# Hybrid attention, state-space and expert block: bias transfers on another queue, a norm folded into PSUM reads, small steps rescheduled

**Profile.** The page is one execution under the profiler, slowest core; times in us unless marked ns, Lnnn a source line. Parts: engine busy times, 40 slices in busy tenths (PEclk is TensorE's granted clock), DMA queues, the critical chain, the costliest instruction groups (busy, mean ns, idle before and its releaser), DMA issues.

```text
span 1488.6 us, 18614 instructions
## 1 busy us (share of the span) xinstructions
PE 1438.9 (97%) x7575; PEld 828.8 (56%) x7575; DVE 591.8 (40%) x1137; ACT 405.7 (27%) x601; POOL 123.0 (8%) x74
## 2 busy tenths in 40 slices
PE   6999899989899999999999999999999999999998
PEld 6898777867688875444444434444434444433443
DVE  6667677677767674111121121121211211211111
ACT  5765556554544442010100100101101101101010
POOL 5111411111111220000000000000000000000000
PEclk9999899999999999999999999999999999999999
DMA  7455344555365869999999999999999999999996
GB/s 249 139 178 179 124 132 145 177 157 162 113 217 179 304 236 383 418 428 428 428 428 429 429 428 430 427 428 429 428 428 428 428 429 429 428 428 427 428 429 289
DMA packets 72657, 491.48 MB, mean 330 GB/s; under 512 B 5168, under 2 KB 7344, under 8 KB 48032
## 3 DMA queue, kind: packets, MB, share of 16 engines
q1 hardware_dynamic: 69360, 487.24, 81.2%
q10 hardware_dynamic: 2736, 3.15, 0.8%
q0 software_dynamic: 512, 0.43, 0.1%
HBM read 489.72 MB, written 1.07 MB: 330 GB/s over the span
## 4 chain that ended last, share of the span: by engine, by line
PE 79%; DMA 9%; DVE 8%; issue 2%; ACT 2%; DVEq 0%; SPq 0%; ACTq 0%
PE ps L1906 26%; PE ps L1944 12%; PE ps L1572 7%; PE ps L1573 7%; PE ps L1574 7%; PE ps L1834 7%; DMA regions<-in_w_gate 6%; PE ps L1886 4%; PE ps L1559 3%; DMA regions<-in_w_up 3%; DVE splits L1014 2%; DVE regions L1145 1%; PE ps L1781 1%; PE ps L1914 1%; PE ps L1937 1%
## 5 line engine op out<-in xcount | busy, mean ns | idle before, releaser
L1906 PE MATMUL ps<-regions,sig 128*64 128x512 f32 x2048 | 463.4, 594 | 4.9 <-DMA regions<-in_w_gate 4.6
L1906 PEld LDWEIGHTS ps<-regions,sig 128*64 128x64 f32 x2048 | 141.8, 137 | 277.6 <-issue 259.2
L1944 PE MATMUL ps<-regions,tmp 128*64 128x512 f32 x1024 | 225.1, 592 | 0.0
L1572 PE MATMUL ps<-splits,regions_r 128*128 128x512 f32 x512 | 209.1, 408 | 4.2 <-issue 2.3
L1573 PE MATMUL ps<-splits,regions_r 128*128 128x512 f32 x512 | 203.2, 397 | 0.0
L1574 PE MATMUL ps<-splits,regions_r 128*128 128x512 f32 x512 | 203.2, 397 | 0.0
L701 ACT ACTIVATE splits<-halves 128x1024 fp32r<-128x1024 f32 x152 | 159.7, 1057 | 114.9 <-PE ps L1574 109.1
L1014 DVE TENSOR_TENSOR splits<-halves,splits 128x1024 fp32r<-128x1024 f32 x114 | 144.5, 1272 | 50.3 <-ACT splits L701 49.2
L887 ACT ACTIVATE work<-work 128x512 f32<-128x512 f32 x32 | 20.1, 629 | 475.8 <-DVE work L1499 475.8
L1944 PEld LDWEIGHTS ps<-regions,tmp 128*64 128x64 f32 x1024 | 71.7, 137 | 131.9 <-issue 129.5
L1834 PEld LDWEIGHTS ps<-craw,regions 128*128 128x128 f32 x1024 | 119.2, 192 | 25.6 <-issue 25.2
(11 more groups left out here) (296 smaller groups left out, 1224.7 us busy)
## 6 DMA issues: line engine op xcount, KB each, us to landing
regions<-in_w_gate SPq DMA_DIRECT2D x64, 2048.0 KB, 30.1
regions<-in_w_up SPq DMA_DIRECT2D x64, 2048.0 KB, 28.4
regions<-in_w_down SPq DMA_DIRECT2D x64, 2048.0 KB, 31.2
halves<-in_w_in SPq DMA_DIRECT2D x48, 1024.0 KB, 5.2
halves<-in_w_br_b SPq DMA_DIRECT2D x8, 1024.0 KB, 5.1
halves<-in_w_mem_kv SPq DMA_DIRECT2D x8, 1024.0 KB, 5.0
halves<-in_w_br_a SPq DMA_DIRECT2D x4, 1024.0 KB, 5.5
halves<-in_w_br_c SPq DMA_DIRECT2D x4, 1024.0 KB, 6.1
```

Source lines behind the costliest of these rows:

```text
L1572: pe.matmul(out, lhs[0], rhs[0], start=start, stop=False, skip_group_check=True)
L1906: last = pe.matmul(ps[64 * h:64 * h + 64, bank, :], xgT[:, 4 * k + c], eslots[slot][:, c, h * NB:(h + 1) * NB], start=(k == 0 and c == 0), ...
L1944: last = pe.matmul(ps[64 * h:64 * h + 64, D_BANK, :], actT[:, c, 64 * k:64 * k + 64], eslots[slot][:, c, h * NB:(h + 1) * NB], start=False ...
```

**Old kernel.**

- time, median of 3: 1488.98 us (1487.62 to 1491.7)
- the profiled execution's own time: 1490.34 us
- its span: 1488.6 us
- busy: PE, PEld: 1438.9 us (97%), 828.8 us (56%)
- busy: DVE, ACT, POOL: 591.8 us (40%), 405.7 us (27%), 123.0 us (8%)
- read from HBM: 489.72 MB, 330 GB/s over the span
- mean granted TensorE clock: 0.991

**Reference program.**

```python
h = rms_norm(x, norm_mix)                              # x (1, 256, 1024)
proj = h @ w_in                                        # q, k, v, z, xbc, dt, q_x, three gates
y_a = chunk_attention(q_a, k_a, v_a, ..., rel_bias)    # 16 heads of 64, chunks of 64, q/k norm by head
y_b = mamba2_branch(z, xbc, dt_raw, ...)               # 32 heads of 64, state 128, 4 groups
# memory attention, 4 heads of 256, 256 memory tokens
kv = rms_norm(mem, mem_gain) @ w_mem_kv                # k is then normed by head, v is not
y_c = memory_attention(q_x, kv, x_q_gain, x_k_gain)
merged = sum(sigmoid(gate_i) * (y_i @ w_br_i))
x = x + merged @ w_out
x = x + moe_ffn(rms_norm(x, norm_ffn), ...)            # top 4 of 32 experts, each three 1024 x 1024 matrices
```

**Modification.** The first four transfers of the relative bias are issued by SyncE ahead of the loads of the second `z` block, where ScalarE issued them behind the first `spread` step. The memory is transposed and projected without its norm; the norm's factor, one per memory token, is applied as ScalarE copies the projected keys and values from PSUM. The decay step, the head norms, the memory's squares, the head pairs of the attention (`scores2` to `values2`), the memory heads and the cuts of the experts' bias go to other quarters of the list. The squares of the head norms get a buffer of their own place (`craw`), and the memory keys are now normed ahead of the memory queries.

```diff
@@ schedule() @@
-    at(8, "decay")
+    at(z0 + 6, "decay")
...
-    norm_of_heads("q", z0 + 14, z0 + 19)
-    norm_of_heads("k", z0 + 21, z0 + 26, (z0 + 28, z0 + 30))
-    norm_of_heads("qx", first("ga", 0) + 1, first("ga", 0) + 6)
-    norm_of_heads("kx", first("mv", 0) + 1, first("mv", 0) + 5, (first("mv", 0) + 6, first("mv", 0) + 6))
+    norm_of_heads("q", (z0 + 15, z0 + 18), (z0 + 17, z0 + 19), z0 + 22)
+    norm_of_heads("k", (z0 + 21, z0 + 24), (z0 + 23, z0 + 25), z0 + 26, (z0 + 27, z0 + 30))
+    mv = first("mv", 0)
+    norm_of_heads("kx", (mv + 1, mv + 3), (mv + 2, mv + 4), mv + 5, (mv + 6, mv + 7))
+    norm_of_heads("qx", (mv + 5, mv + 7), (mv + 6, mv + 8), mv + 9)
...
-        at(first("mv", 0) + 2 + part, "headT", "qx", part)
-        at(first("mv", 0) + 7 + part, "headT", "kx", part)
-
-    w0 = first("bb", 0)
-    for p in range(A_HEADS // 2):
-        at(w0 + 4 * p, "scores2", p)
-        at(w0 + 4 * p + 1, "exp2", p)
-        at(w0 + 4 * p + 2, "soften2", p)
-        at(w0 + 4 * p + 3, "probsT2", p)
-        at(w0 + 4 * p + 5, "values2", p)
-    w0 = first("mv", 0) + 9
+        at(mv + 8 + part, "headT", "kx", part)
+        at(mv + 10 + part, "headT", "qx", part)
+
+    for p, block in enumerate((("bb", 0), ("bb", 1), ("gb", 1), ("bb", 2), ("bb", 3), ("mk", 0), ("mk", 1), ("mv", 0))):
+        w0 = QUARTERS * BLOCK_AT[block]
+        at(w0, "scores2", p)
+        at(w0 + 1, "exp2", p)
+        at(w0 + 2, "soften2", p)
+        at(w0 + 3, "probsT2", p)
+        at(w0 + 5, "values2", p)
+    w0 = mv + 12
...
-    at(first("gb", 1), "memsquare")
-    at(first("gb", 1) + 2, "memnorm")
+    w_bb1 = QUARTERS * BLOCK_AT[("bb", 1)]
+    at(w_bb1 + 1, "memsquare")
+    at(w_bb1 + 3, "memnorm")
     for c2 in range(4):
-        at(first("ga", 0) + c2, "memT", c2)
+        at(first("ga", 0) + max(c2, 1), "memT", c2)
...
-            at(first("gc", 0) + 2 + 6 * n + part, "bias", n, part)
+            at(first("gc", 0) - 2 + 6 * n + part, "bias", n, part)
@@ SyncE @@
+                if m == 2 * BLOCK_AT[("z", 1)]:
+
+                    sp.wait_ge(sem("rel_stored"), 16)
+                    for h in range(4):
+                        sp.dma_start(bias4[:, h], bias_of(h)).then_inc(bias_landed[h], 16)
-                if m == 2 * BLOCK_AT[("gb", 1)]:
+                if m == 2 * BLOCK_AT[("bb", 1)]:
...
-                    sp.wait_ge(misc_ready, MISC_AT[("headT", "kx", 1)] + 2)
+                    sp.wait_ge(misc_ready, MISC_AT[("headT", "qx", 1)] + 2)
                     expert_load(0, 1)
+                if m == 2 * BLOCK_AT[("gc", 0)]:
+
+                    sp.wait_ge(sem("head_sums"), 4 * TT)
+                    bias_load(0)
                 if m == 2 * BLOCK_AT[("gc", 1)]:
 
                     sp.wait_ge(misc_ready, values_end(A_HEADS + X_HEADS - 1))
                     expert_load(0, 2)
-
-                    sp.wait_ge(sem("silu_out"), CONV_T // 2)
-                    bias_load(0)
+                    bias_load(1)
...
                 if m == 2 * BLOCK_AT[("bc", 1)] + 1:
-                    bias_load(1)
+                    bias_load(2)
                 if m == 2 * BLOCK_AT[("wo", 1)]:
 
                     sp.dma_start(x_sb, x.rearrange("a (t p) d -> p (a t) d", p=P)).then_inc(sem("x_again"), 16)
-                    bias_load(2)
@@ ScalarE @@
-                        act.activation(dst, src, func).then_inc(gemm_taken, 1)
+                        if name in ("mk", "mv"):
+                            act.wait_ge(sem("mem_rooted"), 1)
+                            act.activation(dst, src, func, scale=rs_m[:, h:h + 1]).then_inc(gemm_taken, 1)
+                        else:
+                            act.activation(dst, src, func).then_inc(gemm_taken, 1)
...
-                    if u == 0 and d == 0:
-                        act.wait_ge(sem("rel_stored"), 16)
-                        for h in range(4):
-                            load_bias(h)
@@ VectorE @@
                 elif kind == "memnorm":
                     dve.wait_ge(sem("mem_squares"), TT)
-                    link(rstd_here(rs_m, ss_m, D))
-                    for t in range(TT):
-                        dve.tensor_scalar(mem_sb[:, t], mem_sb[:, t], rs_m[:, t:t + 1], None, ALU.mult)\
-                            .then_inc(sem("mem_scaled"), 1)
+                    rstd_here(rs_m, ss_m, D).then_inc(sem("mem_rooted"), 1)
@@ TensorE @@
-                    pe.wait_ge(sem("mem_scaled" if kind == "memT" else "rows_scaled"), 2)
+                    if kind == "memT":
+                        pe.wait_ge(sem("mem_landed"), 16)
+                    else:
+                        pe.wait_ge(sem("rows_scaled"), 2)
```

More of the change, by code:

```diff
@@ L149, in schedule, with norm_of_heads @@
         at(ends + 3 + p, "yT", p)
-    def norm_of_heads(name, squares, root, scale=()):
+    def norm_of_heads(name, squares, sums, root, scale=()):
         for t in range(TT):
-            at(squares + 2 * t, "square", name, t)
-            at(squares + 2 * t + 1, "headsum", name, t)
+            at(squares[t], "square", name, t)
+            at(sums[t], "headsum", name, t)
         at(root, "headnorm", name)
@@ L293, in hybrid_block_kernel @@
         q_raw, k_raw, v_sb = by_token(11), by_token(2), by_token(3)
-        squares = S[:, 8, D:2 * D]
         qT = by_channel(4)
@@ L386, in hybrid_block_kernel @@
         rs_q, rs_qx = rt[:, 0, 0:TT * A_HEADS], rt[:, 1, 0:TT * X_HEADS]
-        NORMS = {"q": (q_raw, A_HEADS, rs_q, 0), "k": (k_raw, A_HEADS, ss_h, 1), "qx": (qx_raw, X_HEADS, rs_qx, 2),
-                 "kx": (kx_raw, X_HEADS, ss_h, 3)}
+        NORMS = {"q": (q_raw, A_HEADS, rs_q, 0), "k": (k_raw, A_HEADS, ss_h, 1), "kx": (kx_raw, X_HEADS, ss_h, 2),
+                 "qx": (qx_raw, X_HEADS, rs_qx, 3)}
         g_sb, u_sb, sg_sb, gu_sb = (work[:, k] for k in range(4))
@@ L395, in hybrid_block_kernel @@
         spare = craw[:].rearrange("p a b t -> p (a b t)")
-        bias_raw = spare[:, 0:D]
+        bias_raw = squares = spare[:, 0:D]
         pick = sb("pick", [P, BLK], BF16)
@@ L470, in expert_src, with bias_of @@
             return w[e].rearrange("(h p c) n -> h p c n", h=2, p=P)[half]
+        def bias_of(h):
+            return bass.AP(tensor=bias_dram.tensor, offset=h * SKEW, ap=[[1, P], [1, T]])
         def backwards(v):
@@ L673, in load_bias @@
             def load_bias(h):
-                src = bass.AP(tensor=bias_dram.tensor, offset=h * SKEW, ap=[[1, P], [1, T]])
-                act.dma_start(bias4[:, h % 4], src).then_inc(bias_landed[h % 4], 16)
+                act.dma_start(bias4[:, h % 4], bias_of(h)).then_inc(bias_landed[h % 4], 16)
             act.dma_start(x_in[:, 1], x[0, P:T]).then_inc(sem("x_landed1"), 16)
@@ L705, in _ @@
                         act.wait_ge(sem("small_landed"), 16 * 12)
-                        act.wait_ge(sem("head_sums"), 2 * TT)
                     for k in range(MISC_GROUPS[kind]):
@@ L786, in _ @@
                     if name == "q":
-                        act.wait_ge(sem("cs_ready"), 4)
-                    if name == "qx":
-                        act.wait_ge(unit_used, block_end("bb", 1))
+                        act.wait_ge(sem("factors_set"), 4 * TT)
+                    if name == "kx":
+                        act.wait_ge(sem("mem_squares"), TT)
                     act.activation(squares, raw[:, t], ACT.Square).then_inc(sem("head_squares"), 1)
@@ L799, in _ @@
                     act.wait_ge(sem("mem_landed"), 16)
+                    act.wait_ge(sem("head_sums"), 2 * TT)
                     for t in range(TT):
```

**Estimate beforehand.** TensorE sets the pace to about 580 us, then the experts' weights fill the DMA engines; 13.0 us of waits plus 6.4 us of clock, 19.4 us, against 3.5 us of new waits give 16 us less: 1473 us, range 1463 to 1483.

**After the run.** About level: a run takes 0.31% less time than it did.

The changed kernel takes 1484.22 us (median of 9 runs, 1479.95 to 1486.63) against 1487.84 us for the kernel before in the same comparison: ratio 0.9969, 95% interval 0.9956 to 0.9983. It is faster, by 3.6 us and not by the 16 us of the forecast.

What follows compares the result with a forecast made beforehand.

Steps and rivals of the forecast that it cites:

- 13.0 us of waits: TensorE's waits at the first state product (5.7 us), L1650 (4.8 us) and L1559 (2.5 us), expected to go wholly or mostly.
- 6.4 us of clock: Two 40 us stretches, shares 0.07 and 0.09: the lowered clock after the removed stops goes with them, 6.4 us together.
- 3.5 us of new waits: Estimated cost: norms crowd the memory projection, later head pairs meet them, and the weights' queue waits on the last memory value product.
- 9.5 us in net: TensorE's waits over the kernel: 13.0 us taken away with 3.5 us of new ones set against them.
- The stop of 5.7 us at the first state product: Before L1781, after ScalarE's four bias transfers issued in 3.31 us; handing them to the weights' queue should remove it.
- The waits of the memory stretch, 4.8 and 2.5 us: At L1650 and L1559, where norms and head pairs crowd VectorE; dropped scalings, moved query norm and spread pairs remove most.
- The 4.4 us at the later state units: At L1781, stays: the attention query norm moves three quarters, the state units' period, so meets them in the same phase.

**Why the prediction was right in direction and wrong in size.**

The forecast was 1473 us (1463 to 1483) from 1489: 13.0 us of waits and 6.4 us of clock gone, 3.5 us of new waits. Measured were 1484.22 us against 1487.84.

**Main cause.** TensorE's waits were to fall by 9.5 us in net; they fell by 4.3 us between the two profiled executions, and by 1 us over the timed runs once the time lost to the lowered clock is taken off. Of the waits that the forecast removed, the bias transfers gave back 3.2 us, and the rest nearly cancelled. Two mechanisms of about equal weight did it. The first: TensorE's longest stops beside the norms (4.2 us before, 2.4 and 4.2 us after) hold some 2.1 us each in which a VectorE operation is held up while GpSimd subtracts, and moving norms and head pairs only changed which operation was caught: 11 such operations cost 20.6 us before and 13 cost 23.3 us after. With GpSimd's subtractions given to VectorE the changed kernel took 1475.99 us instead of 1484.22 (with the clock's loss off 1468.7 instead of 1473.0). The second: SyncE, held for a value product that the change had put three quarters later, issued weights late: with its two waits one half block later the kernel took 1480.84 us (with the clock's loss off 1468.7 too). GpSimd's subtractions were there before the change as well, and were not taken away there: the forecast left them out, and how much of their price the change added is not shown.

**The stop of 5.7 us at the first state product goes with the bias transfers: half right.** They were the cause, but 2.5 us stay. With the transfers moved alone the kernel took 1485.14 us against 1488.09, and the stop was 2.5 us. The step that failed took the whole stop for the transfers' 3.31 us of issue time; two function table loads of 1.28 us and VectorE's operations beside GpSimd stand there as well, and which of them makes the 2.5 us is not shown.

**The waits of the memory stretch, 4.8 and 2.5 us, mostly go: wrong for the larger.** This is the step that failed most. The stop of 4.2 us in it was read as crowding by the memory norm. In the changed kernel the norm ran behind the stop's place, and waits of 1.1 and 2.4 us stood there all the same; in front of the longer one two scalings that take 0.55 us took 2.71 us beside a GpSimd subtraction. In the kernel before, one product of two columns took 2.25 us in place of 0.16. Folding the norm alone gave 1487.70 us against 1486.70, no gain, though the stop shrank by the 1.4 us of the scalings. The Trainium skill, SBUF — State Buffer, section "SBUF: two separate sides", says that VectorE and GpSimd share one pair of ports under an exclusive lock: a VectorE operation in a two-port mode, or with two SBUF inputs where GpSimd's reads SBUF too, and a GpSimd operation exclude each other for the whole instruction. The traces agree: the stretched operations read SBUF alone and outlast GpSimd's (2.34 us long at that stop) by 1.1 us at most, while copies from PSUM beside GpSimd's subtraction kept 0.55 us and sums over one SBUF tile kept 1.21 us. The 2.5 us did go: with the waits around them, at the memory's transposes and first key block, 5.3 us became 2.1 us.

**The lowered clock goes with the stops, 6.4 us: unsafe as a term.** The two stretches counted did return to the full level (2.4 GHz), but the 40 us that hold a stop of 4.2 us at another state unit came to 0.87 of the full clock, 5.2 us lost. Over the timed runs the mean clock rose from 0.990 to 0.993, worth 3.8 us; with the bias transfers alone it hardly moved (14.0 us lost against 14.5). The clock differs by run in one and the same kernel, from 0.990 to 0.995 in the changed one, which alone is 7 us of time.

**The 4.4 us at the later state units stay: right in the sum, wrong in the reason.** They are 4.7 us, in other shares: 2.4 and 2.0 became 0.5 and 4.2. The reason given was that the query norm moves by three quarters, the period of the state units. Only its last step does; its squares and sums move by one or two, and its stop shrank from 2.4 to 0.5 us. The key norm, which the forecast did not price, met another unit: its stop grew from 2.0 to 4.2 us, with one of its 32-column operations at 2.35 us instead of 0.19 beside a GpSimd subtraction. That the sum held is luck. With the key norm at its old quarters the stop was 3.1 us and the time 1482.30 us, which is not clear of the changed kernel's; with GpSimd's subtractions given to VectorE 0.9 us was left.

**New waits of 3.5 us: mechanism right, size close.** The forecast named the weights' queue behind the last memory value product. In the profiled pair the waits of the late dense part grew from 3.0 to 7.4 us, by 4.4. SyncE stood from 466.6 to 487.7 us, and ScalarE waited 19.7 us for weights against 2.8. The Trainium skill, DMA: Bandwidth & Descriptors, section "Anatomy of one DMA — SWDGE (gpsimd) path", says of transfers that GpSimd issues that the DMA engines do not wait on semaphores: the wait is spent at the issuing sequencer, ahead of the dispatch. The trace shows the same for SyncE's: the weights behind the waiting load were issued at 489.0 us, and at 477.0 us once they stood ahead of it. With both the queue and the key norm repaired the kernel took 1480.49 us, so these two do not explain the whole miss. With the clock's loss off they are worth 5.7 us together and the GpSimd subtractions 4.3 us; that the three add up was not tried.

What stays open: the 2.1 us wait ahead of the second key block, which no repair touched; what GpSimd's subtractions cost the kernel before the change; and how much of GpSimd's remaining skips and carries could leave VectorE's way. The last two were not tried.

**What to carry to other kernels.**

Before a stop is put down to the step that stands in front of it, compare the durations of the same operation: one that takes 2.25 us where its neighbours take 0.16 names another engine, and moving the step will not help. Help from GpSimd can be paid for by VectorE when both work in SBUF; here taking 38 subtractions back to VectorE made the kernel 6.8 us faster by the ratios, 4.3 us with the clock's loss off, although VectorE was the busier engine. On an in-order transfer queue, a load with a late wait belongs behind the loads that are needed sooner, and the wait has to be followed when the step that it waits for is moved.

**What the runs showed of the hardware that was not expected.**

- VectorE products, differences and scalings on SBUF alone were held up until a GpSimd operation ended, however small they were: 128 x 2 elements from 0.16 to 2.25 us. Copies of 128 x 384 from PSUM kept 0.55 us, and sums over 128 x 1024 in SBUF kept 1.21 us beside the same subtraction. 38 subtractions of 1.22 us added to VectorE raised its busy time by 23.4 us instead of 46.
- The granted clock of one kernel varies from run to run (0.987 to 0.992 before), and its times by some 7 us. With that loss taken off, the times of the kernel before agree within about 1.3 us (standard deviation) where the raw ones have 2.1. Differences of a few microseconds between such kernels are read more safely that way; a kernel that makes the clock fall less often then has to be credited with that apart.
